# Joined changes to start, SSD stage and end of a 922-unit weight-streaming block pair, and 128-column rope tiles for two latent heads

## The edit

It joins several edits. At the start, the loads of `mem` and of `x_cols` wait for units to be used, the squares of `mem` and the building of `x_t` move to later units, and ScalarE's table is loaded by a one-column copy. The `dt` projection is computed transposed (weights as the stationary operand, 256 tokens as columns) and turned back. The four state space groups are unrolled, and the turn of a group's output moves from the end of the group to slices of the next one. The first load of the short convolution is issued before the last group ends. The rotated parts of two latent heads become one 128-column tile, with the shared rotated key placed in either half of a zero-padded tile. The last four units are computed one token half after the other, and the final norm and store are done per half, shared by VectorE and ScalarE, with the store issued by SyncE. The three zero units at the end of the stream are gone.

```
-        pool.wait_ge(raw_landed[0], 16)
         for b in range(2):
-            load_tile(mem_v, At(b), b % 2, [])
+            load_tile(mem_v, At(b), b % 2, [(unit_used, RING + 3 + b)])
...
+        norm(0)
         for n in range(4):
+            pool.wait_ge(unit_used, RING + 12 + n)
             if n:
                 pool.wait_ge(x_in, 16 * n)
...
-            if (b, k) in ((0, 3), (0, 4), (1, 0), (1, 1)):
+            if (b, k) in ((0, 6), (0, 7), (1, 2), (1, 3)):
...
-            if b in (1, 2) and k % 2 == 1:
-                x_high(4 * (b - 1) + k // 2)
+            if b == 2:
+                x_high(k)
...
-        for t in range(TH):
-            for c in range(16):
-                w = slice(32 * c, 32 * c + 32)
-                a_hi, a_lo = (x3_t[x][:, c, t * P:(t + 1) * P] for x in range(2))
-                out = ps_y[:, 32 * t:32 * t + 32]
-                nc.tensor.matmul(out, a_hi, w_hi[:, u.slot, w], start=c == 0, stop=False)
-                nc.tensor.matmul(out, a_hi, w_lo[:, u.slot, w], start=False, stop=False)
-                mm = nc.tensor.matmul(out, a_lo, w_hi[:, u.slot, w], start=False, stop=c == 15)
+        for c in range(16):
+            w = slice(32 * c, 32 * c + P)
+            x_hi, x_lo = (x3_t[x][:, c, :] for x in range(2))
+            out = ps_y[:, 0:TOK]
+            nc.tensor.matmul(out, w_hi[:, u.slot, w], x_hi, start=c == 0, stop=False)
+            nc.tensor.matmul(out, w_lo[:, u.slot, w], x_hi, start=False, stop=False)
+            mm = nc.tensor.matmul(out, w_hi[:, u.slot, w], x_lo, start=False, stop=c == 15)
...
-            if p == 15:
-                turn_tile(At(TURN["sy"], i, 1), yb, s_tile, n.times(1, 1))
+        def turn_group(p, n):
+            for h in range(2):
+                if p == 2 + 2 * h:
+                    pe.wait_ge(s_tile, n + 1)
+                    pe.wait_ge(turn_lo, 2 * (TURN["sy"] + n) + h + 2)
+                    for c in range(2):
+                        for t in range(TH):
+                            at = (2 * h + c) * P
+                            mm = nc.tensor.transpose(ps_y[:, (c * TH + t) * P:(c * TH + t + 1) * P],
+                                                     yb[:, t, at:at + P], ident[:, :])
+                    mm.then_inc(turned, 1)
...
+            if last:
+                pool.wait_ge(s_y, 4)
+                all_stored(STORED["sc"] + 2)
+                load_short(0)
...
-                    for t in range(TH):
-                        mm = nc.tensor.transpose(turn[1][:, t * P:(t + 1) * P], lq[J % 3][:, t, 64:192],
-                                                 ident[:, :])
-                    mm.then_inc(l_qr_ps, 1)
+                    if J % 2 == 0:
+                        for t in range(TH):
+                            mm = nc.tensor.transpose(turn[1][:, t * P:(t + 1) * P], lrope[J // 2 % 2][:, t, :],
+                                                     ident[:, :])
+                        mm.then_inc(l_qr_ps, 1)
...
-        def rotate(J):
+        def rotate(j):
...
-            if p % 2 == 1 and (p + 1) // 2 < 16:
-                rotate((p + 1) // 2)
+            if p % 4 == 3 and (p + 1) // 4 < 8:
+                rotate((p + 1) // 4)
...
+        def last_units(u, src, chunk, bank):
+            for n in range(SPLIT_T):
+                pe.wait_ge(lo_ready, u + n + 1 + RING)
+            for t in range(TH):
+                out = acc[2 * bank + t][:, :]
+                for n in range(SPLIT_T):
+                    for c in range(UCH):
...
+                        mm = nc.tensor.matmul(out, a_lo, w_hi[:, s, w], start=False,
+                                              stop=n == SPLIT_T - 1 and c == UCH - 1)
+                mm.then_inc(unit_used, SPLIT_T // TH)
...
+        for t in range(TH):
+            summed(At(U0["oout"] + 37 + 2 * t))
+            oout_add(3, t).then_inc(sums_out, 1)
...
+            dve.wait_ge(rstd_ready, 8 + t)
+            dve.wait_ge(fin_mul, 2)
+            for b in range(2):
+                nc.vector.tensor_scalar(res[:, b, t, :], res[:, b, t, :], rstd[:, 14 + t:15 + t], None, ALU.mult)\
+                    .then_inc(fin_ready, 1)
```

More of the change, by code:

```diff
@@ L55 @@
     _b += _nb
-N_UNITS = _u + LEAD
+N_UNITS = _u
+SPLIT_T = 4
 class At:
@@ L375, in _ @@
             load(At(u))
+        out_v = halves(io["out"])
+        for t in range(TH):
+            for b in (0, 2, 1, 3):
+                s_ = fin_ready if b < 2 else fin_act
+                sp.wait_ge(s_, 2 * t + b % 2 + 1)
+                sp.dma_start(out_v[:, t, b * NBW:(b + 1) * NBW], res[:, b, t, :]).then_inc(fin_out, 16)
+        sp.wait_ge(fin_out, 16 * 8)
     @block.gpsimd
@@ L608, in sc_pair @@
                 load_z(g)
+            if last:
+                pool.wait_ge(s_y, 4)
+                all_stored(STORED["sc"] + 2)
+                load_short(0)
             pool.wait_ge(s_gm, g.times(1))
             pool.tensor_tensor(g_r[:, :], g_ms[:, :], expo[:, :], ALU.pow).then_inc(s_gr, 1)
[L611 to L615, removed]
+            store_block(ev_v, "sc", 2 * i + 1, 0, At(13 + 2 * i), 1)
+        for n in range(4):
+            sc_pair(n, n == 3)
         all_stored(STORED["eout"])
[L617 to L622, removed]
-            for t in range(TH):
-                pool.dma_start(sc_in[:, t, :, :].rearrange("p a n -> p (a n)"),
-                               ev_v[:, t, 6144 + 2048 * j:6144 + 2048 * (j + 1)]).then_inc(c_in, 16)
+        pool.wait_ge(c_ut, 2)
+        pool.wait_ge(c_wt, 2)
+        load_short(1)
         residual("eout", dx_v[2], halves(d_x4), lambda b: (sums_out, B0["eout"] + b + 3), 0)
@@ L679, in _ @@
             load_tile(halves(d_x4), At(b), b % 2, free)
[L680 to L685, removed]
+        for t in range(TH):
+            pool.wait_ge(mean_ready, 8 + t)
+            pool.tensor_tensor(rstd[:, 14 + t:15 + t], mean[:, 14 + t:15 + t], expo[:, 0:1], ALU.pow)\
+                .then_inc(rstd_ready, 1)
     @block.tensor
@@ L912, in _ @@
         pe.wait_ge(m_lo, 5)
-        for t in range(TH):
-            for c in range(16):
-                w = slice(32 * c, 32 * c + 32)
-                a_hi, a_lo = (x3_t[x][:, c, t * P:(t + 1) * P] for x in range(2))
-                out = ps_y[:, 32 * t:32 * t + 32]
-                nc.tensor.matmul(out, a_hi, w_hi[:, u.slot, w], start=c == 0, stop=False)
-                nc.tensor.matmul(out, a_hi, w_lo[:, u.slot, w], start=False, stop=False)
-                mm = nc.tensor.matmul(out, a_lo, w_hi[:, u.slot, w], start=False, stop=c == 15)
+        for c in range(16):
[5 more added lines that the diff above has]
+            mm = nc.tensor.matmul(out, w_hi[:, u.slot, w], x_lo, start=False, stop=c == 15)
         mm.then_inc(unit_used, 1)
         def time_steps(p):
-            if p == 3:
-                pe.wait_ge(dt_v, 3)
+            if p == 1:
+                pe.wait_ge(dt_v, 1)
+                for t in range(TH):
+                    mm = nc.tensor.transpose(ps_y[:, TOK + 32 * t:TOK + 32 * t + 32], dt_t[:, t * P:(t + 1) * P],
+                                             ident[0:32, 0:32])
+                mm.then_inc(pe_once, 1)
+            if p == 5:
+                pe.wait_ge(dt_v, 4)
                 pe.wait_ge(mask_ready, 2)
@@ L974, in ssd, with sc_beside @@
                                          start=True, stop=True)
+                pe.wait_ge(turn_lo, 2 * (TURN["sy"] + g) + 2)
                 nc.tensor.matmul(ps_y[:, :], cv[:, 5, P:TOK], st[:, :], start=True, stop=True).then_inc(s_y, 1)
-            if p == 15:
-                turn_tile(At(TURN["sy"], i, 1), yb, s_tile, n.times(1, 1))
-        with pe.Fori(0, 4) as i:
-            pair_of("sc", 0, i, 1, 8, x3_t, 0, lambda p: ssd(p, i))
+        def turn_group(p, n):
[4 more added lines that the diff above has]
+                    for c in range(2):
+                        for t in range(TH):
+                            at = (2 * h + c) * P
+                            mm = nc.tensor.transpose(ps_y[:, (c * TH + t) * P:(c * TH + t + 1) * P],
+                                                     yb[:, t, at:at + P], ident[:, :])
+                    mm.then_inc(turned, 1)
+        def sc_beside(p, g):
+            ssd(p, g)
+            if g:
+                turn_group(p, g - 1)
+        for g in range(4):
+            pair_of("sc", 2 * g, 0, 0, 8, x3_t, 0, lambda p: sc_beside(p, g))
         def short(p, j):
@@ L1049, in omem_beside @@
                 pe.wait_ge(r_kr, 1)
-                for t in range(TH):
-                    mm = nc.tensor.transpose(ps_s[:, t * P:(t + 1) * P], kr_pad[:, t, :], ident[:, :])
+                for a in range(2):
+                    at = 64 * (1 - a)
+                    for t in range(TH):
+                        mm = nc.tensor.transpose(ps_s[:, (a * TH + t) * P:(a * TH + t + 1) * P],
+                                                 kr_pad[:, t, at:at + P], ident[:, :])
                 mm.then_inc(pe_once, 1)
```

(169 more changed lines are left out.)

148 lines of the change are left out of this document (88 added, 60 removed).

## The program it belongs to

```
def rope(t, pos):
    half = MLA_ROPE // 2
    ...
    return jnp.concatenate([t1 * cos - t2 * sin, t1 * sin + t2 * cos], axis=-1).astype(t.dtype)
def even_layer(x, mem_n, ...):
    proj = rms_norm(x, norm_w) @ w_in
    sc_b, sc_c, sc_v, sc_z, ssd_z, ssd_xbc, ssd_dt, mq, mz = _split(proj, EVEN_SPLITS)
    ...
    dt = jax.nn.softplus(ssd_dt.astype(jnp.float32) + ssd_dt_bias.astype(jnp.float32))   # 32 columns
    ...
    y_b = ssd_chunked(xs, dt, a, bm, cm) + xs * ssd_d[:, None]
    y_b = y_b * silu(ssd_z); y_b = y_b * rsqrt(mean(y_b * y_b) + EPS)      # per group of 512
    return x + jnp.concatenate([y_a, y_b, y_m], axis=-1) @ w_out
def odd_layer(x, mem_n, positions, ...):
    q = (rms_norm(c_q, mla_q_norm_w) @ mla_w_uq).reshape(b_, l_, 16, 128 + 64)
    q_nope, q_rope = q[..., :128], rope(q[..., 128:], positions)
    k_rope = jnp.broadcast_to(rope(k_r[:, :, None, :], positions), (b_, l_, 16, 64))
    y_c = causal_block_attention(q_full, k_full, v) * jax.nn.silu(z_c)
    return x + jnp.concatenate([y_c, y_m], axis=-1) @ w_out
```

## Where the time went without the edit

| what | value |
|---|---|
| median of 3 runs (lowest, highest) | 2774.18 us (2772.35, 2777.26) |
| profiled execution, its span | 2776.7 us, 2775.2 us |
| PE busy | 2712.0 us (98%), 12515 matmuls |
| DVE, ACT, POOL busy | 1529.3, 1348.5, 199.4 us |
| HBM traffic over the span | 212 GB/s |
| 512-column matmuls, start to start in steady state | about 0.227 us |
| transposes of the rotated query parts (L1092) | 32, 6.1 us busy |

### Its profile

The page is one execution under the profiler, slowest core; times in us unless marked ns, Lnnn a source line. Parts: engine busy times, 40 slices in busy tenths (PEclk is TensorE's granted clock), DMA queues, the critical chain, the costliest instruction groups (busy, mean ns, idle before and its releaser), DMA issues. The chain is left out here.

```text
span 2775.2 us, 36799 instructions
## 1 busy us (share of the span) xinstructions
PE 2712.0 (98%) x12515; PEld 2256.4 (81%) x12515; DVE 1529.3 (55%) x1865; ACT 1348.5 (49%) x1775; POOL 199.4 (7%) x285
## 2 busy tenths in 40 slices
PE   8999999999999999999999999999998999999997
PEld 6788888888888888888888878888777889788886
DVE  5444455656555555554444644436776755556754
ACT  6444455654444444444444544434554445555543
POOL 2100011100000000000000001001100000121100
PEclk9999999999999999999999999999999999999998
DMA  8766666676655565556666766647656666675564
GB/s 310 268 217 217 214 228 210 197 235 216 224 197 189 182 196 187 188 192 207 218 197 216 237 207 206 218 160 242 202 193 203 233 214 213 224 268 191 175 214 157
DMA packets 161355, 586.94 MB, mean 211 GB/s; under 512 B 18928, under 2 KB 18976, under 8 KB 160496
## 3 DMA queue, kind: packets, MB, share of 16 engines
q1 hardware_dynamic: 133488, 485.55, 53.3%
q0 software_dynamic: 27776, 100.15, 10.9%
HBM read 543.63 MB, written 43.56 MB: 212 GB/s over the span
## 5 line engine op out<-in xcount | busy, mean ns | idle before, releaser
L1617 DVE TENSOR_TENSOR w_lo<-raw,w_hi 128x1024 fp32r<-128x1024 f32 x922 | 1124.0, 1224 | 979.9 <-ACT w_hi L1158 973.1
L1158 ACT ACTIVATE w_hi<-raw 128x1024 fp32r<-128x1024 f32 x922 | 968.5, 1059 | 929.6 <-PE acc L703 884.7
L701 PE MATMUL acc<-w_hi,x_t_hi 128*128 128x512 f32 (+1 forms) x2400 | 955.7, 398 | 1.0 <-DVE w_lo L1617 0.9
L703 PE MATMUL acc<-w_hi,x_t_lo 128*128 128x512 f32 (+1 forms) x2400 | 935.8, 390 | 0.0
L702 PE MATMUL acc<-w_lo,x_t_hi 128*128 128x512 f32 (+1 forms) x2400 | 934.6, 389 | 0.0
L703 PEld LDWEIGHTS acc<-w_hi,x_t_lo 128*128 128x128 f32 x2400 | 451.9, 188 | 93.8
L701 PEld LDWEIGHTS acc<-w_hi,x_t_hi 128*128 128x128 f32 x2400 | 452.7, 189 | 92.6 <-DVE w_lo L1617 3.2
L702 PEld LDWEIGHTS acc<-w_lo,x_t_hi 128*128 128x128 f32 x2400 | 452.9, 189 | 90.4 <-issue 1.9
L701 PE MATMUL acc<-w_hi,ff_t_hi 128*128 128x512 f32 x352 | 137.3, 390 | 0.0
L703 PE MATMUL acc<-w_hi,ff_t_lo 128*128 128x512 f32 x352 | 137.0, 389 | 0.0
L702 PE MATMUL acc<-w_lo,ff_t_hi 128*128 128x512 f32 x352 | 136.9, 389 | 0.0
(11 more groups left out here) (371 smaller groups left out, 2627.8 us busy)
## 6 DMA issues: line engine op xcount, KB each, us to landing
raw<-stream SPq DMA_DIRECT2D x922, 512.0 KB, 4.2
d_in<-tile POOLq DMA_DIRECT2D x20, 512.0 KB, 3.6
d_ev<-tile POOLq DMA_DIRECT2D x20, 512.0 KB, 3.7
d_x<-tile POOLq DMA_DIRECT2D x16, 512.0 KB, 4.0
xin<-d_x POOLq DMA_DIRECT2D x16, 512.0 KB, 7.4
qkv<-d_in POOLq DMA_DIRECT2D x32, 192.0 KB, 3.6
xin<-x POOLq DMA_DIRECT2D x8, 512.0 KB, 7.6
gates<-d_in POOLq DMA_DIRECT2D x8, 512.0 KB, 5.6
```

Of the source, the lines that this page charges most:

```text
L701: nc.tensor.matmul(out, a_hi, w_hi[:, s, w], start=first and c == 0, stop=False)
L703: mm = nc.tensor.matmul(out, a_lo, w_hi[:, s, w], start=False, stop=last and c == UCH - 1)
L1158: nc.scalar.activation(w_hi[:, u.slot, :], raw[:, u.slot, :], ACT.Copy).then_inc(hi_ready, 1)
L1617: nc.vector.tensor_tensor(w_lo[:, s, :], raw[:, s, :], w_hi[:, s, :].bitcast(F32), ALU.subtract).then_inc(lo_ready, 1)
```

## Forecast, written ahead of the run

TensorE, busy 98% of the span, was taken to bound the kernel. Gains of 8 + 8 + 12 + 11 + 3 + 5 = 47 us gave some 2727 us; 3 us taken off for new waits made it 2730 us, range 2718 to 2748.

## On the chip

New time over old: 0.9959, so close to no change.

The changed kernel takes 2761.64 us (median of 6 runs, 2759.07 to 2766.22) against 2773.64 us before in the same comparison: ratio 0.9959, interval 0.9947 to 0.9971. It is 12 us faster, where 44 us were forecast. The profiled executions' spans are 2761.7 and 2775.2 us.

What follows compares the result with a forecast made beforehand.

Steps and rivals of the forecast that it cites:

- the start: Loads at the kernel's start: spreading them where the DMA engines are full, between 50 and 100 us, gives back about 8 us.
- the state space groups: Turns of the groups' output: four waits, 8.9 us, with lowered clock behind each, vanish when moved into the next group: 12 us.
- `dt`: The dt projection: 48 matmuls of 256 columns replace 96 taking 15.4 us, and the clock should hold: about 8 us won.
- the short convolution: Its load lands earlier, removing one wait of 8.5 us and some 2.5 us of clock behind it: 11 us.
- the rope tiles: Rotated parts of latent heads: 16 of 32 transposes go, two are added, 14 x 0.19 = 2.7 us, about 3.
- the end: Last units, final norm and store: per-half work and shared store cut about 8 us, less a new stall: net 5 us.
- held slices: Moved slices make waits anew, 3 us; half turns and unrolled code delaying weight splits could give near 2782 us; slower: 0.02.
- The stall of TensorE before the last four units: At the kernel's end: TensorE waits until all four last units are split, a new stall of about 2.7 us.

## Afterwards

### Why the prediction was wrong

**Main cause.** The forecast was 2730 us; the kernel takes 2761.6 us, because two of the six gains did not come: the start took 11.9 us more where 8 less were forecast, and the state space groups gave 1.2 us where 12 were forecast. The larger miss, the start, comes from a store that stood behind dependent copies in GpSimd's program. With only the order of GpSimd's instructions changed (the three dependent copies that build the attention bias put behind the stores of the mem projections), the kernel takes 2737.1 us; with the second half of three turns moved two slices later as well, 2730.8 us. That this meets the forecast is in part luck: it takes an edit that the forecast did not have, and its terms miss both ways. Between the traces before and with both edits the start gave 9.6 us (forecast 8), `dt` 9.7 (8), the groups 10.6 (12), the short convolution 8.4 (11), the rope tiles 1.6 (3) and the end 5.4 (5).

**Start: "spreading the loads should give back about 8 us" had the wrong sign.** The first stage, the memory projections, ended 11.9 us later (last matmul at 120.3 us instead of 108.4), and with the start's edits taken back the kernel took 2747.0 us. The step that failed was to put the old gap down to full DMA engines. They were 0.98 busy from 90 to 100 us, but only 0.52 from 87 to 90 us, inside the old gap. What TensorE waited for was split weights, those waited for ScalarE, and ScalarE waited 12.4 us for GpSimd to store an output tile. That store stood in GpSimd's program behind three copies, each of which needs the one before it. The change held back the loads ahead of the copies, so the copies began at 69.2 us instead of 52.8, the store went out at 98.8 instead of 87.0, ScalarE's wait grew to 22.5 us and TensorE's to 20.5. The DMA share tells crowding from order: from 90 to 100 us, inside the new gap, the DMA engines were 0.48 busy, and with the store ahead of the copies TensorE ran without loss at 0.98. That order lets the spread loads show their worth: the stage ends at 97.8 us, 10.6 us before the old kernel's. The Trainium skill, page "Perfetto Trace Analysis", section "Sequencer Loop", says that a sequencer takes its instructions one after another and that they wait for their semaphores; the trace agrees, for the store was issued only at 98.8 us.

**Turns of the groups: "moved into the next group they should vanish: 12 us" failed.** The old waits of 8.9 us (three of 2.8 us and one of 0.4, and the clock stayed at 1.00 behind the short one, against the forecast's "lowered clock behind each") went, and three new ones of 3.4 us came (10.2 us). The turn was split into two halves that share one PSUM bank, so the second half waits until VectorE has read the first; VectorE does that behind three rounds of convolution taps of 2.5 us each, with a split of 1.2 us beside each round, which is more than the 2.7 us of a unit. The stretch from the last `dt` matmul to the next stage became only 1.2 us shorter, and even that is not the turns': in the old trace nine starts of 512-column matmuls right behind `dt` still came at the lower clock, 3.8 us where nine at 0.227 us take 2.0, an estimate of 1.7 us that the `dt` edit gave back here. With the second half two slices later the stretch was 10.4 us shorter than before, near the 12 forecast (8.7 without those 1.7), and the kernel took 2753.1 us. The step that failed is that moving the turn ends its wait: moved, it made new waits of the same size. The forecast had named held slices only as a way to end slower, and had taken 3 us for them. The Trainium skill, page "Perfetto Trace Analysis", section "Matmuls", advises independent groups of matmuls to rotate through PSUM banks, so that emptying one overlaps the next; the trace agrees, with 3.4 us for each of the three turns whose second half waited for the bank of the first.

**`dt`: 8 us, measured 9.7.** 48 matmuls of 256 columns took 5.6 us instead of 15.3 for 96 of 32 columns, and the clock stayed at 1.00 instead of falling to 0.56. Both halves of the step count: at the full clock the old matmuls started every 0.11 us, so 96 would take 10.7 us (an estimate from those starts), and the other 4.6 us were clock.

**Short convolution: 11 us, measured 7.9.** The wait of 8.5 us fell to 1.7 us, not to nothing, so 6.8 us of waits went; the other 1.1 us of the stretch stand against 2.5 us that were forecast for the clock. The step was right in kind and 3 us too large.

**Rope tiles: 3 us, measured 1.6.** From the last latent projection to the first output projection are 137.6 us instead of 139.2, and 137.6 or 137.7 in the traces of all six experiments. The step took 0.19 us for each of 14 transposes from their busy time, but records of pipelined matmuls overlap. If the whole 1.6 us is theirs, it is 1.6 / 14 = 0.11 us each.

**End: 5 us, measured 7.0.** The stall of TensorE before the last four units was forecast as 2.7 us and is 2.6. Each token half is now finished and stored by itself, and 8.6 us pass from the sum of the second half to the end, where 18.5 passed from the first sum. In four of the experiments' traces the last four units ran partly at the lower clock behind the stall, and the end gave 5.4 us.

### What to carry to other kernels

Before loads are moved for bandwidth, follow the waits to the last engine that holds them: a gap that ends in "wait for split weights" may hang on a store three steps back, behind work that nobody needs yet. Moving instructions in an in-order queue moves all that stands behind them, so look for dependent copies in it and put them behind what another engine waits for. When a job is cut in halves to fill slices and both use one bank, leave enough slices between them for the slowest engine in that stretch; a bank for each half would be the other way, which no run tried here.

### What the runs showed of the hardware

Matmuls of 32 columns cost as much as matmuls of 256. At the full clock the 96 of 32 columns started every 0.11 us (four starts in 0.45 us from 1836 to 1841 us), the 48 of 256 columns every 0.12 us (5.6 / 48). The rest of the difference was clock: from 1842 us the granted clock was 0.50, which is the 1.2 GHz level, and the same 32-column matmuls started every 0.21 us. It fell although the rows show TensorE busy all the time. Windows of PE in the trace before:

```profile
1838.00:1840.00 2.00, 2.00 (x20) 1.00 0.81 307
1840.00:1842.00 2.00, 2.00 (x17) 0.79 0.81 190
1842.00:1844.00 2.00, 2.00 (x11) 0.50 0.32 131
```

The same 2.6 us stall before the last four units had two outcomes. In the traces of the change and of the copies moved alone (forward or behind), the last 48 matmuls start within 10.3 to 10.4 us and none is over 470 ns. In the four traces with the start taken back or the half turn moved they take 11.9 to 12.0 us, with matmuls of 628 to 767 ns behind the stall, for TensorE ran at the lower clock behind it. Windows of PE behind the stall, after the change and with the copies behind and the later half turn:

```profile
2741.00:2745.00 4.00, 3.07 (x14) 1.00 0.00 0
...
2708.00:2712.00 4.00, 3.47 (x8) 0.57 0.00 0
```

That is 1.6 us of difference between kernels whose last units are identical; why a stall falls on one side or the other stays open.

A load of `x_cols` issued right behind the skewed copy held GpSimd's next load for 15.3 us, against 6.0 us without the copy ahead of it.
